# Expert gathers that drop the slots without a token, from the third expert on

**Profile.** How to read it: one execution, slowest core, us unless ns; L and a number is a source line. 1 busy time by engine, 2 the same in 40 slices (tenths; PEclk the granted TensorE clock), 3 DMA queues, 4 the chain that set the end, 5 groups by cost and what they waited for, 6 DMA issues and landing times.

```text
span 2305.3 us, 33915 instructions; the slowest of 8 cores (2278.0 to 2305.3 us)
## 1 busy us (share of the span) xinstructions
PE 1868.3 (81%) x11114; PEld 990.4 (43%) x11114; DVE 874.5 (38%) x1710; ACT 833.8 (36%) x1362; POOL 424.3 (18%) x457
## 2 busy tenths in 40 slices
PE   1998999687469998757878888888897698988478
PEld 0443444222235554433335555555532354545243
DVE  1322110444424322127664444444335333322275
ACT  2331101552122221125665666666513222222263
POOL 0001000330011122134420010000001211222345
PEclk9999999888679999777998999999998799999689
DMA  9399999999969999995798899996204599999942
GB/s 223 85 140 142 128 110 108 109 108 118 191 201 294 274 276 262 230 242 181 101 110 114 108 125 115 114 115 93 40 1 165 137 265 283 291 304 267 280 153 105
DMA packets 87851, 386.53 MB, mean 168 GB/s; under 512 B 10224, under 2 KB 10608, under 8 KB 63088
## 3 DMA queue, kind: packets, MB, share of 16 engines
q0 software_dynamic: 43392, 197.42, 57.5%
q1 hardware_dynamic: 43696, 185.72, 25.0%
q10 hardware_dynamic: 576, 1.05, 0.2%
HBM read 427.92 MB, written 179.83 MB: 264 GB/s over the span
## 4 chain that ended last, share of the span: by engine, by line
PE 54%; DMA 25%; ACT 7%; DVE 6%; issue 6%; POOL 1%; SPq 1%; ACTq 0%; DVEq 0%; POOLq 0%
DMA ysd<-ysb 11%; PE ps L562 9%; PE ps L958 7%; PE ps L550 5%; PE ps L1997 5%; DMA xr<-xrow 4%; PE ps L1753 3%; DMA ysd<-ysb,ov 3%; DMA ring<-w 3%; PE ps L971 3%; PE ps L2116 2%; PE ps L2021 2%; PE ps L2095 2%; PE ps L833 2%; PE ps L2063 2%
## 5 line engine op out<-in xcount | busy, mean ns | idle before, releaser
L958 PE MATMUL ps<-xTT,ring 128*128 128x384 bf16 (+1 forms) x2304 | 376.3, 327 | 60.2 <-DMA ring<-w 30.0
L958 PEld LDWEIGHTS ps<-xTT,ring 128*128 128x128 bf16 x2304 | 222.9, 102 | 214.1 <-issue 88.9
L2167 ACT ACTIVATE pt<-ps,cst_s 128x512 bf16<-128x512 f32 (+1 forms) x352 | 196.6, 587 | 119.0 <-PE ps L2068 86.9
L562 PE MATMUL ps<-glu,dg 128*128 128x512 bf16 x992 | 216.5, 381 | 6.3 <-DVE dg L657 6.3
L498 POOL DMA_DIRECT2D w<-w_moe x96 | 49.8, 520 | 752.2 <-PE ps L2068 228.5
L971 PE MATMUL ps<-ring,hdn 128*128 128x512 bf16 x800 | 181.3, 383 | 4.5 <-DVE hdn L1409 4.2
L759 POOL DMA_INDIRECT xt<-xr,r_tokl x96 | 91.2, 950 | 448.1 <-PE ps L941 346.8
L1420 DVE COPY ysb<-ps 128x512 f32<-128x512 f32 x100 | 69.2, 692 | 255.4 <-DMA ysd<-ysb 158.8
L1078 ACT COPY ysb<-ps 128x512 f32<-128x512 f32 x100 | 58.6, 586 | 291.1 <-DMA ysd<-ysb 162.8
L562 PEld LDWEIGHTS ps<-glu,dg 128*128 128x128 bf16 x992 | 96.6, 97 | 126.2 <-issue 9.2
L1409 DVE TENSOR_TENSOR hdn<-ps,sgs 128x384 bf16<-128x384 f32 (+1 forms) x144 | 74.4, 527 | 196.2 <-PE ps L958 168.5
(11 more groups left out here) (251 smaller groups left out, 2608.1 us busy)
## 6 DMA issues: line engine op xcount, KB each, us to landing
w<-w_moe POOLq DMA_DIRECT2D x96, 1024.0 KB, 32.2
ring<-w SPq DMA_DIRECT2D x96, 1024.0 KB
ysd<-ysb SPq DMA_DIRECT2D x96, 512.0 KB
ysd<-zt SPq DMA_DIRECT2D x4, 2048.0 KB, 50.3
xr<-xrow SPq DMA_DIRECT2D x32, 256.0 KB, 3.9
yT<-h SPq DMA_DIRECT2D x32, 256.0 KB
h<-xT SPq DMA_DIRECT2D x28, 256.0 KB, 19.8
wh<-w_qkv POOLq DMA_DIRECT2D x8, 768.0 KB, 19.1
```

Source lines behind the costliest of these rows:

```text
L562: mm = T.matmul(PS[b][:], lhsT=dg[:, c % 2, j, :], rhs=glu[:, c, tt * TT + j:tt * TT + j + TT], start=j == 0, stop=j == 30)
L958: mm = T.matmul(PS[b][:, 0:n], lhsT=wsl(l, e, j, k, hc * 128, 128), rhs=xTT[:, m % 2, k, 0:n], start=k == 0, stop=k == NC8 - 1)
L2167: ex = A.activation(out=pt_[:, s, a:z], in_=PS[psr.slot('s', hh, i)][:, a:z], func=AF.Exp, bias=cst[:, CO['ab'] + hh * 17 + d:CO['ab'] + h ...
```

**Old kernel.**

- median of 3 runs: 2315.43 us (2312.62 to 2439.79)
- the profiled execution: 2306.54 us, span 2305.3 us on the slowest core
- span of the 8 cores: 2278.0 to 2305.3 us, granted clock 0.906 to 0.915
- busy, of the span: PE 81%, DVE 38%, ACT 36%, POOL 18%
- first gather to last in the trace, layer 0: starts at 647 us, expert stage ends near 1010 us
- the same, layer 1: starts at 1803 us, ends near 2150 us
- DMA packets in 647 to 1008 us: 20405, 92.25 MB, mean 256 GB/s

**Computes.**

```python
D_MODEL = 1024; SEQ = 2048; N_EXPERTS = 16; EXPERT_HIDDEN = 512; EXPERT_TOPK = 2
...
for e in range(N_EXPERTS):
    hdn = jax.nn.silu(xf @ w_gate[e]) * (xf @ w_up[e])
    y = y + combine[:, e:e + 1] * (hdn @ w_down[e])      # combine: (T, NE), 2 nonzeros per row
```

**Modification.** The rows of tiles 1 and 2 are gathered, from the third expert on, by a second list `tokx`. It holds the token number plus 4096 wherever the slot number is not below the expert's count of tokens, and the gather carries a bound of 2047, beyond which an index is dropped and no error is raised. The buffer keeps what it held in such a slot. Tile 0 of every expert, all tiles of the first two experts, and the spare experts' gathers are as before. VectorE builds `tokx` in three operations after `tokl`, and `rowid` in four at the start of the stage.

```diff
--- before.py
+++ after.py
@@ -375,6 +375,9 @@
         lball = small("r_lb", [128, 16, 20])
         tokl = small("r_tokl", [128, 4, 16], I32)
         tokf = small("r_tokf", [128, 4, 16])
+        tokx = small("r_tokx", [128, 4, 16], I32)
+        rowid = small("r_rowid", [128, 4])
+        unused = small("r_unused", [128, 4, 16])
         m, mq, se, gw, m1, m2_, d21, e21, den, w1_, w2_ = (small(f"r_{n}", [128, 16]) for n in (
             'm', 'mq', 'se', 'gw', 'm1', 'm2', 'd21', 'e21', 'den', 'w1', 'w2'))
         dd, oh, tq, eg, sel, eq1, sel2, eq2 = (small(f"r_{n}", [128, 16, 4]) for n in (
@@ -745,6 +748,8 @@
                 if n + NBR < NEX:
                     sp_load_w(l, n + NBR)
 
+        last_row = G.to_reg(S_LEN - 1)
+
         def pool_load_x(l, n):
             e = seq[n]
             b, free = xtr.take(l, e)
@@ -755,9 +760,15 @@
                 G.indirect_dma_start(xt[:, b, 0, :], None, xr,
                                      bass.IndirectOffsetOnAxis(ov0[:, 0, e - NE:e - NE + 1], 0)).then_inc(*d_xo[e - NE].up(l))
                 return
+            if n == 2:
+                G.wait_ge(*dv_rt.at(l, 'tokx'))
             for a in range(CAP // 128):
-                G.indirect_dma_start(xt[:, b, a, :], None, xr,
-                                     bass.IndirectOffsetOnAxis(tokl[:, a, e:e + 1], 0)).then_inc(*d_xt[b].up(l, e, a))
+                if n < 2 or a == 0:
+                    G.indirect_dma_start(xt[:, b, a, :], None, xr,
+                                         bass.IndirectOffsetOnAxis(tokl[:, a, e:e + 1], 0)).then_inc(*d_xt[b].up(l, e, a))
+                else:
+                    G.indirect_dma_start(xt[:, b, a, :], None, xr, bass.IndirectOffsetOnAxis(tokx[:, a, e:e + 1], 0),
+                                         bounds_check=last_row, oob_is_err=False).then_inc(*d_xt[b].up(l, e, a))
 
         def pool_spare_w(l, e):
             if e == NE:
@@ -1194,6 +1205,14 @@
             psr.done(('tk', l), r)
             V.wait_ge(*r.now())
             V.tensor_copy(out=tokl[:], in_=tokf[:]).then_inc(*r.up(l, 'tok'))
+            V.tensor_tensor(out=unused[:], in0=rowid[:].unsqueeze(2).to_broadcast([128, 4, 16]),
+                            in1=n16[:].unsqueeze(1).to_broadcast([128, 4, 16]), op=ALU.is_ge).then_inc(*r.up())
+            V.wait_ge(*r.now())
+            V.scalar_tensor_tensor(out=unused[:].rearrange("p a e -> p (a e)"), in0=unused[:].rearrange("p a e -> p (a e)"),
+                                   scalar=float(2 * S_LEN), in1=tokf[:].rearrange("p a e -> p (a e)"), op0=ALU.mult,
+                                   op1=ALU.add).then_inc(*r.up())
+            V.wait_ge(*r.now())
+            V.tensor_copy(out=tokx[:], in_=unused[:]).then_inc(*r.up(l, 'tokx'))
 
 
         def dv_ids(l):
@@ -1329,6 +1348,8 @@
             V.tensor_tensor(out=wrg[:], in0=wr.rearrange("p (c n) -> p c n", n=20),
                             in1=P('g_ffn', l * 8, 8).unsqueeze(2).to_broadcast([128, NC8, 20]),
                             op=ALU.mult).then_inc(*r.up(l, 'wrg'))
+            for a in range(4):
+                V.tensor_scalar(out=rowid[:, a:a + 1], in0=pid, scalar1=float(a * 128), scalar2=None, op0=ALU.add).then_inc(*r.up())
             V.tensor_scalar(out=dump[:], in0=pid, scalar1=float(NE * XROWS), scalar2=None, op0=ALU.add).then_inc(*r.up())
             V.tensor_scalar(out=dump1[:], in0=pid, scalar1=float(NE * XROWS + 1), scalar2=None, op0=ALU.add).then_inc(*r.up())
             if l == 0:
```

**Outcome.** Faster: a run takes 2.9% less time than it did.

| | before | with the change |
|---|---|---|
| median | 2314.02 us (2304.47 to 2439.79, 4 runs) | 2242.41 us (2238.4 to 2249.86, 4 runs) |
| ratio | | 0.9708, 95% interval 0.9662 to 0.9753 |
| profiled execution's span | 2305.3 us (core 3) | 2238.7 us (core 1) |
| expert stage, layer 0 | 344.7 us | 304.1 us |
| expert stage, layer 1 | 330.7 us | 297.9 us |

The kernel is 2.9% faster, some 67 us by the ratio. A stage is taken here from TensorE's first transpose of gathered rows to its last down matmul. The two stages are 73.4 us shorter together; the span is only 66.6 us shorter, since the first stage began 6.7 us later in this execution.

The account below looks back on a forecast made before the run. The prediction took the expert stages as bound by TensorE fed by full DMA engines; about 12 us off each stage, 24 us in all, gave 2291 us, range 2266 to 2315 us, with 0.85 for within 2%.

Parts of the forecast that it names:

- What bounds the stage: Two expert stages, some 350 us each: TensorE has most to do, fed by full DMA engines, feeling part of their delay.
- The cost of what is removed: DMA time freed in each expert stage by packets no longer moved: 14 us by bytes, at most 30 us by packets.
- some 1,790 packets of 2 KB: Gathers of empty slots, without the first two experts' share: packets said to go from each expert stage, 3.7 MB.
- the bound of 30 us: Upper bound of DMA time freed per stage: 1,790 packets at 266 ns each, over 16 engines.
- The share that TensorE gains: TensorE gains only where a DMA wait ends last: about 12 us off each expert stage, 24 us in all.
- 57.7 us of waits: TensorE's waits, both stages: 30.0 us ring weights, 5.6 us a spare expert's weights, 22.1 us behind evictions.
- The best case: Both expert stages: if all of TensorE's waits were recovered, the kernel would take 2258 us.
- The added work: Seven tiny VectorE operations a layer and a bound on gathers of mostly idle GpSimd: called small, no time given.
- The rival: Bounded gathers slow on GpSimd, or empty slots still costing packets: late transposes, near 2325 us; no chance of its own.

**Why the prediction was wrong.**

The forecast was 2291 us, within 2%, with a range of 2266 to 2315 us; measured was 2242.41 us, 2.9% faster. The direction was right, the size by a factor of about three too small.

The main cause of the gain: every empty slot of an expert's list had token number 0, so on each core about 3,450 reads per run, of tiles 1 and 2 from the third expert on, went to one and the same 2 KB row of `xr`, the DRAM tensor of token rows. Such reads held the sixteen DMA engines, and the weight loads and result stores queued among them. With these slots merely pointed at 256 different rows, and not a byte less moved, the kernel ran at 0.9771 and, on another chip, 0.9774 of the time before, against 0.9708 with the change: four fifths of the gain. With all slots of tiles 1 and 2 sent to row 0 it took 2388.06 us, 78 us more than before at the same bytes. It is mainly the sharing and not the place: with the empty slots all on row 1000 the ratio was only 0.9936. The rest, some 11 us on the chip that ran both and 15 us by the ratios, came with dropping the rows, and so their bytes.

- *What bounds the stage.* TensorE fed by full DMA engines, a part of whose delay it feels: right. The Trainium skill's page "DMA: Bandwidth & Descriptors", section "Issuing engines are not separate DMA queues", says that transfers of all issuing engines run on the same 16 DMA engines and interleave. The traces agree: with only GpSimd's gathers altered, the empty slots pointed at 256 rows, the idle time of VectorE and ScalarE before their evictions into `ysb`, for SyncE's stores to land, fell from 239 to 366 us on the eight cores to 1 to 50 us, and in another execution to 28 to 131 us on four cores.
- *The cost of what is removed: the step that failed.* It was sized at 14 us of DMA time per stage by bytes and at most 30 us by packets, with the mean packet of the gathers' queue, 266 ns, called an upper bound. A mean is no bound for the packets that go. The queue gave back 692 us / 16 = 43 us in the first stage on the slowest core, about 35 us by the mean of eight. The mean packet was 269 ns there, and 199 ns once the same number of packets and bytes went to different rows (241 to 269 ns and 188 to 199 ns over the eight cores). That all empty slots name one row was visible in the index list before the run, and the prediction did not ask what it does to the reads.
- *That some 1,790 packets of 2 KB are removed from each stage.* Wrong in form and in number: the whole trace has 87,851 packets before and 87,853 after, with 1,722 more under 512 B for the 3,459 rows that the core drops. With all rows of tiles 1 and 2 dropped, 7,168 on every core, it was exactly 3,584 more. So a packet of these gathers holds two rows, and two dropped rows leave one nearly empty packet. Counted so, the bound of 30 us would have been 15 us, still further from what was measured.
- *The share that TensorE gains: 12 us a stage, under half of 57.7 us of waits.* Missed, in part through the cost above; that under half of the waits would go was a guess without a row behind it. TensorE's waits for weights and behind the evictions fell from 57.7 to 5.6 us on the slowest core (45 to 66 us before and 0 to 17 us after over the eight), and its idle time in the two stages by 52.1 us.
- *The best case, 2258 us with all waits recovered: not low enough.* The time ended below it, because the matmuls got shorter as well: 21.3 us less busy time for the same 3904 matmuls, with the granted clock of the stages up from 0.92 and 0.95 to 0.97 (the two levels are 1.2 and 2.4 GHz). Before, TensorE had idled 72.4 us in these stages, most of it in short waits: 17 of at most 9.4 us make up the 57.7 us. Idle and busy time go together in three kernels: over the eight cores the stages hold 60 to 76 us of idle time and 587 to 603 us of busy time before, 18 to 26 us and 572 to 582 us with the change, and 116 to 142 us and 607 to 620 us with all slots of tiles 1 and 2 on row 0. So a wait in a TensorE-bound stage was worth its own length plus what the clock lost with it: 52.1 + 21.3 = 73.4 us on the slowest cores, 47.6 + 16.8 = 64.4 us by the mean of eight.
- *The added work.* Small, as said: with the change VectorE made 14 operations more than before (1724 against 1710) and was busy 2.5 us more. A bounded gather took GpSimd 998 ns and an unbounded one 953 ns. The rival, that a bounded gather is slow to prepare or an empty slot still costs its full packet, did not come: TensorE waits 36.5 us for gathers against 33.8 us, both times for the first gather of each layer alone.
- *What did not change the answer.* With all of tiles 1 and 2 dropped from the third expert on, twice the bytes, the kernel took 2237.83 us: hardly any DMA wait was left to win there.

Open: why row 0 is some 15 us (0.6%, ratio 0.9936) worse than row 1000. The first two experts and the spare ones read row 0 for their empty slots in both kernels, so a row of their own for the rest also thins the reads of row 0; no run parts that from the place in memory. What inside the memory makes repeated reads slow was not tried either, nor whether it matters that all eight cores do it at once. The same page of the Trainium skill, section "Latency and other measured facts", tells of copies that fall to half their rate at certain row pitches and offers memory channels that are hit together as an inference. No run here varies a pitch. What was measured is one row, 256 neighbouring rows, and one row for each expert, 100 rows apart; the last kept most of the cost (ratio 0.99).

**What to carry to other kernels.**

In a padded gather, look at which address the padding names. If it is one default row, spread it over many rows or drop it by a bound; the first saves no bytes and had four fifths of the gain here. When the DMA engines read as full, divide share by packets for each queue: a mean that differs between kernels with the same packets and bytes, as 269 and 199 ns here, points to reads that wait and not to bytes that flow. And add to TensorE's waits what the clock loses around them before a ceiling is set.

**What the runs showed of the hardware.**

- Reads of one DRAM row by many slots of a gather are slow: the mean packet of the gathers' queue took 322 to 339 ns with some 7,200 reads of row 0 from tiles 1 and 2 on a core, 241 to 269 ns with some 3,450, and 188 to 199 ns with none, at the same packets and bytes (eight cores each).
- The packets of the other queue did not get slower with it: 271 ns before, 270 ns with the change.
- A gather's index beyond its bound still leaves its packet: 3,459 rows dropped on a core made 1,722 packets small, and removed none. A packet of these gathers holds two rows of 2 KB.
- The DMA engines' busy share stayed at 0.94 (0.95 before) in the first stage while the rate rose from 253 to 275 GB/s, and to 283 GB/s with the slots spread, at a share of 0.94.
- One kernel's time differs by chip: the kernel before took 2310.1 us on one and 2288.73 us on another, more than the bytes of this change are worth.
